# A banded-attention layer on one core: the value products of two head pairs in one accumulation of sixteen key groups, in place of six and ten groups added up

## The chip, the cores and the metric

The kernel runs on one core of a Trainium2 chip. The metric is device time in microseconds (us), lower is better; before the change it is 2551.93 us, the median of three runs (2550.58 to 2551.99).

The names of the engines follow the profile: PE is the matrix engine, PEld its weight loads, DVE, ACT and POOL are the vector, scalar and general engines, SP and ACT issue the transfers.

## The reference, cut to what matters

Two layers of a block with a convolution branch and a banded attention branch, then a recurrent block. In each layer the change touches only the product of probabilities and values inside the attention (16 query heads of 64, 4 key heads, 512 positions, blocks of 128 queries that see their own block and both neighbours, at most 128 positions away):

```python
s = jnp.einsum('bqkgd,bskd->bkgqs', qb, kb) * scale + bias_band
...
pr = (e / denom[..., None]).astype(vb.dtype)
return jnp.einsum('bkgqs,bskd->bqkgd', pr, vb)
...
yb = _window_attention(q, k, v, bias_band, sink[i]) * jax.nn.silu(b_z)
h = h + jnp.concatenate([ya, yb], axis=-1) @ w_out[i]
```

## The kernel before, in words

Nearly all of the work is weight matmuls. A weight matrix streams from memory in 450 units of 128 x 1024 numbers into a ring of four buffers (`raw`). ACT rounds each unit into `WH` (`prep`, `high`), POOL subtracts to get the low part `WL`, and PE multiplies every 128 x 128 tile three times with 512 columns (`three`: high by high, high by low, low by high). The three instructions L1577, L1578 and L1579 are called a dense triple below. They are fp32r matmuls; each is one weight load and one matmul in the trace.

Each of the two layers has a stage called Z here, in which PE works through the two gate matrices `a_z` and `b_z` (32 units, 256 dense triples) and has the attention pushed in between. The stage is written out as `Z_STEPS` = 26 steps by the table `Z_CUTS`: steps 0 and 25 hold 8 dense triples, the others 10. All engines run the same list of 26 steps, each with its own part of the work, and semaphores tie them together:

- PE, after the dense triples of step n: value products where n asks for them, then, where n is a multiple of 3, the scores of head pair t = n/3 (`scores`, 32 small matmuls at L1772).
- DVE, step 3t: takes the scores from PSUM (L1170, eight reductions, `scores_taken`); step 3t+1: `finish`, the reciprocals; step 3t+2: `block_turns`, transposes the probabilities into `TX` and the tile at the front of `H` (`pt_ready`).
- ACT, step 3t: the exponentials; step 3t+2: the scaling by the reciprocals (`norms`, L709).

The value products work on two head pairs at once (a "pair" in the code's `values(pair, part)`, four of them in a layer; t = 2·pair and 2·pair+1). Keys stand in 16 groups of 32. The matmuls of one key group are eight: four query quarters i by two heads hh, each with 32 rows of keys, 64 columns of values and 32 to 96 queries for each of two t. They are fp32 matmuls (32 x 64 tiles); each is two weight loads and two matmuls in the trace, so four instructions, where a dense matmul is two. They accumulate in the four PSUM banks `att`, `stat`, `tr0` and `tr1` (`VALUE_BANKS`). The scores of the blocks b = 2, 0 and 3 use these banks too.

Before the change a pair is done in two insertions: `values(pair, 0)` with six key groups (48 matmuls) at the end of steps 6, 12, 18 and 24, and `values(pair, 1)` with ten key groups (80 matmuls) at the end of steps 7, 13, 19 and 25. After the first, DVE (`att_out`, L1195) and ACT (`far_out`, L701) copy two banks each into `H`; after the second, DVE adds the four banks to what was copied (`att_add`, L1202). In steps 6, 12 and 18 the scores of the next t follow right behind the first insertion, and those of the blocks 2 and 0 wait there for the copies (`att_ready`, `att_far`), since they write the same banks.

The Z stage is followed by the output product OUT (`pair_unit`, L1601 to L1607), whose input tiles 0 to 7 come from the convolution and 8 to 15 from the attention times the gate (`silu`, `xhigh`, `xlow`).

PE's program between the loops is written out: the Z stage of one layer is some 5050 instructions in a row, with no loop in it.

Of the kernel before, what the change touches and what calls it, by code (L numbers as in the profile page):

```python
# [23 lines left out]
CT = WC // P  # L24
DH = 64
HQ, HKV, GQ = 16, 4, 4
# [3 lines left out]
NB = S // BLK  # L30
# [41 lines left out]

BLOCKS = (1, 2, 0, 3)
Z_STEPS = 3 * CT + 2
Z_CUTS = [0, 8] + [8 + 30 * t + k for t in range(CT) for k in (10, 20, 30)] + [256]
UNITS_AT = [[u for u in range(Z_U) if Z_CUTS[s] <= u * UT + UT - 1 < Z_CUTS[s + 1]] for s in range(Z_STEPS)]
assert Z_CUTS[-1] == Z_U * UT
# [58 lines left out]
def value_steps(i):  # L136

    def seen(k):
        near = [b for b in range(NB) if abs(4 * b + i - k) <= 4]
        return k, near[0], near[-1] + 1  # L140

    return [[seen((i + s) % GROUPS_OF) for s in some] for some in ((12, 0, 1, 4, 5, 6), (9, 2, 3, 7, 8, 10, 11, 13, 14, 15))]


def queries_of(kb):
# [5 lines left out]
def build(nc, x, pin, lvec, vec2, relb, onehot, band, eye, w, out):  # L151
# [4 lines left out]
    with ctx:  # L156
# [222 lines left out]
        def _(sp):  # L379
# [62 lines left out]
            for ly in range(DEPTH):  # L442
                u0 = ly * LAYER_U
                if ly:
                    sp.wait_ge(hsum_ready, ly * NT + NT)
                    sp.dma_start(lv[:, :], lvec[ly]).then_inc(lv_in, 16)
                units(u0, 4, 8)
                if ly == 0:
                    sp.wait_ge(line_ready, 1)
                    sp.dma_start(line_dram.ap(), T[0:HQ, 2 * S:3 * S]).then_inc(line_out, 16)  # L450
                    sp.wait_ge(line_out, 16)
                    sp.dma_start(bias_dram, bass.AP(line_dram, P - 1, [[S, HQ], [-1, P], [1, 3 * BLK]])).then_inc(line_out, 16)
                units(u0, 8, 12)
                sp.wait_ge(line_out, 32)
                load_bias(0)
                units(u0, 12, Z0 + NB)
                for t in range(1, CT):

                    sp.wait_ge(scores_taken, ly * (2 * PAIRS) + 2 * NB * t)
                    load_bias(t)  # L460
                    if t < CT - 1:
                        units(u0, Z0 + NB * t, Z0 + NB * (t + 1))
                pair_units(u0, OUT0 - RING, OUT0)
                pair_units(u0, OUT0, OUT0 + RING)
                sp.wait_ge(y_ready, ly * NT + NT)
                for c in range(4):
                    if c == 2:
                        pair_units(u0, OUT0 + RING, OUT0 + 8)
                        sp.wait_ge(xl_ready, ly * (3 * NT) + 2 * NT)
                    if ly:  # L470
                        sp.wait_ge(h_out[c], ly * 16)
                    h_dma(c, False, ly == 0)
                sp.wait_ge(pv_done, ly * CT + CT)
                sp.dma_start(praw, pin[bass.ds(ly, 1)].rearrange("a p n -> (a p) n")).then_inc(p_in, 16)

                pair_units(u0, OUT0 + 8, PE0 - RING)
                units(u0, PE0 - RING, PG0 + 12)
                for c in range(4):
                    sp.wait_ge(h_ready, ly * NT + 4 * (c + 1))
                    h_dma(c, True)  # L480
                    if c < 2:
                        units(u0, PG0 + 12 + 8 * c, PG0 + 20 + 8 * c)
                    elif c == 2:
                        pair_units(u0, LAYER_U - RING, LAYER_U)
                        units(u0, LAYER_U, LAYER_U + RING)
# [65 lines left out]
        def _(act):  # L551
# [80 lines left out]
            for ly in range(DEPTH):  # L632
# [63 lines left out]

                def far_out(pair):

                    act.wait_ge(pv_done, ly * CT + (2 * pair + 1))
                    for i in (1, 3):  # L700
                        act.activation(att_part(pair, i), value_bank(i), ACT.Copy).then_inc(att_far, 1)  # L701

# [8 lines left out]
                def value_copies(g):  # L711

                    if g:
                        act.wait_ge(pv_done, ly * CT + CT // 2)
                    else:
                        act.wait_ge(v_out, ly * 16 + 16)
                    for i in range(4):
                        act.dma_start(Y[i * QB:(i + 1) * QB, value_part(0):value_part(GROUPS_OF)].rearrange("p (k c) -> p k c", c=P),
                                      bass.AP(v_dram, g * P, [[2 * P, QB], [QB * 2 * P, GROUPS_OF], [1, P]])).then_inc(vr_in[g], 16)
# [6 lines left out]
                for n, ended in enumerate(UNITS_AT):  # L726
# [4 lines left out]
                    for u in ended:  # L731
# [6 lines left out]
                        elif u // 2 < CT:  # L738
                            act.wait_ge(ln_ready, ly * CT + (u // 2 + 1))
                            act.activation(tl(T, 5), tl(Y, u // 2), ACT.Tanh).then_inc(ln_th, 1)  # L740
                    if n % 6 == 0 and n:
                        far_out(n // 6 - 1)
                    if n == Z_STEPS - 2:
                        act.wait_ge(y_ready, ly * NT + CT)
                        for t in range(CT):
# [227 lines left out]
        def _(dve):  # L973
# [56 lines left out]
            for ly in range(DEPTH):  # L1030
# [149 lines left out]
                def block_turns(t):  # L1180
                    base = ly * (2 * PAIRS) + 2 * NB * t
                    if t >= 2:
                        dve.wait_ge(pv_done, ly * CT + t // 2 * 2)
                    for c, b in enumerate(BLOCKS):
                        for hh in range(2):
                            dve.wait_ge(probs_ready, base + 2 * c + hh + 1)
# [3 lines left out]
                            last.then_inc(pt_ready, 1)  # L1190

                def att_out(pair):
                    dve.wait_ge(pv_done, ly * CT + (2 * pair + 1))
                    for i in (0, 2):
                        dve.tensor_copy(att_part(pair, i), value_bank(i)).then_inc(att_ready, 1)  # L1195

                def att_add(pair):
                    dve.wait_ge(pv_done, ly * CT + (2 * pair + 2))
                    dve.wait_ge(att_ready, 6 * (ly * CT // 2 + pair) + 2)
                    dve.wait_ge(att_far, 2 * (ly * CT // 2 + pair + 1))  # L1200
                    for i in range(4):
                        dve.tensor_tensor(att_part(pair, i), att_part(pair, i), value_bank(i), ALU.add).then_inc(att_ready, 1)  # L1202

                def silu(j):

                    dve.wait_ge(z_th, ly * NT + (j + 1))
                    did(stt(tl(T, j % 2), tl(T, 2 + j % 2), 1.0, tl(T, j % 2), ALU.add, ALU.mult))
                    if j >= CT:
                        dve.wait_ge(att_ready, 6 * (ly * CT // 2 + (j - CT) // 2 + 1))
                    settle()  # L1210
                    y = tl(Y, j) if j < CT else tl(H, QT + j - CT)
                    dve.tensor_tensor(y, y, tl(T, j % 2), ALU.mult).then_inc(y_ready, 1)
# [1 line left out]
                for n, ended in enumerate(UNITS_AT):  # L1214
                    for u in ended:
# [6 lines left out]
                        else:  # L1222
# [1 line left out]
                                swish(j)  # L1224
                            taken(Z0 + 2 * j + 2)
                            stt(tl(T, j % 2), G[j % 2][:, :], 0.5, rs[:, :], ALU.mult, ALU.mult).then_inc(tile_out, 1)
                    if n % 6 == 0 and n:
                        att_out(n // 6 - 1)
                    if n == Z_STEPS - 2:
                        for t in range(CT):  # L1230
                            xlow(t, tl(Y, t), x0 + (NT + t + 1))
                    if n % 6 == 1 and n > 1:
                        att_add(n // 6 - 1)
                    if n // 3 < CT:
                        (scores, finish, block_turns)[n % 3](n // 3)

# [336 lines left out]
        def _(pe):  # L1573
# [121 lines left out]
            for ly in range(DEPTH):  # L1695
# [57 lines left out]
                def scores(t):  # L1753
                    for b in BLOCKS:
                        if b == 0 and t == 0:
                            pe.wait_ge(v_ready, ly * 2 + 2)
                        elif b == 1 and t:
                            pe.wait_ge(scores_taken, ly * (2 * PAIRS) + 2 * NB * t)
                        elif b == 2 and t >= 2 and t % 2 == 0:
                            pe.wait_ge(att_ready, 6 * (ly * CT // 2 + t // 2 - 1) + 1)  # L1760
                            pe.wait_ge(att_far, 2 * (ly * CT // 2 + t // 2 - 1) + 1)
                        elif b == 0 and t >= 2 and t % 2 == 0:
                            pe.wait_ge(att_ready, 6 * (ly * CT // 2 + t // 2 - 1) + 2)
                            pe.wait_ge(att_far, 2 * (ly * CT // 2 + t // 2))
                        elif b == 2 and t >= 2:
                            pe.wait_ge(att_ready, 6 * (ly * CT // 2 + t // 2))
                        for hh in range(2):
                            r = slice(hh * DH, (hh + 1) * DH)
                            for c in range(4):
# [3 lines left out]
                                                 tl(H, KT + t // GQ)[r, k0:k1], start=True, stop=True)  # L1773
                            last.then_inc(scores_done, 1)

                def values(pair, part):
                    t = 2 * pair
                    if part == 0:
                        pe.wait_ge(pt_ready, ly * (2 * PAIRS) + 2 * NB * (t + 2))
                        if t % GQ == 0:  # L1780
                            pe.wait_ge(vr_in[t // GQ], 64 * (ly + 1))
                    else:
                        pe.wait_ge(scores_taken, ly * (2 * PAIRS) + 2 * NB * min(CT, t + 3))
                        pe.wait_ge(att_ready, 6 * (ly * CT // 2 + pair) + 2)
                        pe.wait_ge(att_far, 2 * (ly * CT // 2 + pair + 1))
                    for n, each in enumerate(zip(*(value_steps(i)[part] for i in range(4)))):
                        for i, (k, b0, b1) in enumerate(each):
                            rows = slice(i * QB, (i + 1) * QB)
                            c = value_part(k)
                            for hh in range(2):  # L1790
                                to = VALUE_BANKS[i][hh * DH:(hh + 1) * DH, 0:2 * BLK].rearrange("p (t c) -> p t c", t=2)
                                last = pe.matmul(to[:, :, b0 * QB:b1 * QB], Y[rows, c + hh * DH:c + (hh + 1) * DH],  # L1792
                                                 turned(hh, k, b0, b1)[rows, :, :], start=n == 0, stop=n == (5, 9)[part])
                    last.then_inc(pv_done, 1)


                for n in range(Z_STEPS):
                    for kt in range(Z_CUTS[n], Z_CUTS[n + 1]):
# [8 lines left out]
                            last.then_inc(w_used, 1)  # L1807
                        if kt == 2:
                            turn_values()
                    if n % 6 < 2 and n >= 6:  # L1810
                        values(n // 6 - 1, n % 6)
                    if n % 3 == 0 and n // 3 < CT:
                        scores(n // 3)

# [195 lines left out]
```

## Time and profile before

| what | value |
|---|---|
| median of three runs | 2551.93 us |
| the profiled execution: span | 2549.6 us |
| runs beyond that span (starting and ending the program) | 2.3 us |
| PE busy | 2543.0 us |
| DVE, ACT, POOL busy | 1323.9, 981.9, 1417.0 us |
| Z stage of layer 1 / layer 2 on PE, about | 260 to 524 us / 1147 to 1411 us |
| granted TensorE clock, mean | 1.000 |

The profile's rows of matmuls overlap, since matmuls are pipelined and their ends are modelled. The time that something costs on PE is therefore read from start to start: in a run of dense matmuls they start every 0.227 us, and an insertion costs what lies between the start of the last dense matmul ahead of it and the first one behind it, less that 0.227 us.

### The profile page before, as it was taken

The numbers are of one execution on the slowest core, as the hardware profiler recorded it, in microseconds if no ns is written. First come the engines' busy times: TensorE is split into PE (matmuls) and PEld (weight loads), VectorE is DVE, ScalarE is ACT, GpSimd is POOL, SyncE is SP. The second block draws the span as 40 slices with busy tenths as digits, with TensorE's granted clock in tenths as the row PEclk, the third lists the DMA queues.
The fourth block names the chain that finished last, engine by engine and source line by source line (L and its number), as shares of the span: only waits on it lengthen the run. The fifth ranks groups of instructions, "written<-read, shape, count | busy, mean of one in ns | idle before, by whom it ended". The sixth has DMA issues, their size and how long they took to land.

```text
span 2549.6 us, 38612 instructions
## 1 busy us (share of the span) xinstructions
PE 2543.0 (100%) x13968; PEld 2092.2 (82%) x13968; DVE 1323.9 (52%) x2230; ACT 981.9 (39%) x1516; POOL 1417.0 (56%) x1812
## 2 busy tenths in 40 slices
PE   9999999999999999999999999999999999999999
PEld 7888888888888888888888888888888888888887
DVE  7877766530062387777664301634654655522622
ACT  6222365532262341223655312634322666323521
POOL 6555545455565555555444455555666767655554
PEclk9999999999999999999999999999999999999999
DMA  7333243242333333223333432333333323422322
GB/s 259 102 99 97 92 127 113 96 154 94 99 105 127 115 118 98 98 99 99 111 113 103 158 99 91 99 132 114 109 99 125 99 99 99 140 94 96 99 92 106
DMA packets 87617, 284.79 MB, mean 112 GB/s; under 512 B 8592, under 2 KB 24720, under 8 KB 84432
## 3 DMA queue, kind: packets, MB, share of 16 engines
q1 hardware_dynamic: 77856, 277.89, 32.8%
q10 hardware_dynamic: 9648, 5.36, 1.0%
q8 instruction: 75, 1.23, 0.2%
q14 instruction: 38, 0.31, 0.0%
HBM read 269.55 MB, written 16.81 MB: 112 GB/s over the span
## 4 chain that ended last, share of the span: by engine, by line
PE 100%; DVE 0%; issue 0%; ACT 0%; DVEq 0%
PE acc L1577 19%; PE acc L1579 19%; PE acc L1578 19%; PE sc L1579 6%; PE sc L1578 6%; PE sc L1577 6%; PE sc L1601 3%; PE sc L1603 3%; PE acc L1607 3%; PE acc L1603 3%; PE sc L1607 3%; PE acc L1601 3%; PE tr L1577 1%; PE tr L1579 1%; PE tr L1578 1%; PE att L1792 1%
## 5 line engine op out<-in xcount | busy, mean ns | idle before, releaser
L525 POOL TENSOR_TENSOR WL<-raw,WH 128x256 fp32r<-128x256 f32 x1792 | 1402.2, 817 | 1101.8 <-ACT WH L554 1101.5
L554 ACT ACTIVATE WH<-raw 128x1024 fp32r<-128x1024 f32 x450 | 471.9, 1057 | 1172.2 <-PE acc L1579 652.6
L1577 PE MATMUL acc<-XH,WH 128*128 128x512 f32 x2128 | 831.0, 390 | 0.0
L1578 PE MATMUL acc<-XL,WH 128*128 128x512 f32 x2128 | 828.4, 389 | 0.0
L1579 PE MATMUL acc<-XH,WL 128*128 128x512 f32 x2128 | 828.0, 389 | 0.0
L1577 PEld LDWEIGHTS acc<-XH,WH 128*128 128x128 f32 x2128 | 399.4, 188 | 87.2 <-issue 4.5
L1579 PEld LDWEIGHTS acc<-XH,WL 128*128 128x128 f32 x2128 | 399.4, 188 | 83.4
L1578 PEld LDWEIGHTS acc<-XL,WH 128*128 128x128 f32 x2128 | 399.4, 188 | 82.4
L1577 PE MATMUL sc<-XH,WH 128*128 128x512 f32 x640 | 249.0, 389 | 0.0
L1578 PE MATMUL sc<-XL,WH 128*128 128x512 f32 x640 | 249.0, 389 | 0.0
L1579 PE MATMUL sc<-XH,WL 128*128 128x512 f32 x640 | 249.0, 389 | 0.0
L981 DVE SCALAR_TENSOR_TENSOR Y<-tr,lv,Y 128x503 f32 (+13 forms) x240 | 175.4, 731 | 2.3 <-DVE T L1074 2.2
L981 DVE SCALAR_TENSOR_TENSOR T<-tr,lv,T 128x498 f32<-128x498 f32 (+6 forms) x224 | 163.5, 730 | 0.0
L981 DVE SCALAR_TENSOR_TENSOR T<-acc,rs 128x512 f32<-128x512 f32 (+1 forms) x78 | 53.1, 682 | 205.1 <-PE acc L1579 205.1
L1578 PEld LDWEIGHTS sc<-XL,WH 128*128 128x128 f32 x640 | 120.1, 188 | 25.0
L1579 PEld LDWEIGHTS sc<-XH,WL 128*128 128x128 f32 x640 | 120.1, 188 | 24.9
L1577 PEld LDWEIGHTS sc<-XH,WH 128*128 128x128 f32 x640 | 120.1, 188 | 24.9
L1248 DVE TENSOR_TENSOR H<-H,sc 128x512 f32 x16 | 10.3, 684 | 172.8 <-PE sc L1607 116.8
L1601 PE MATMUL sc<-XH,WH 128*128 128x512 f32 x320 | 98.7, 390 | 0.2
L1607 PE MATMUL acc<-XL,WH 128*128 128x512 f32 x320 | 98.6, 389 | 0.0
L1607 PE MATMUL sc<-XL,WH 128*128 128x512 f32 x320 | 98.6, 389 | 0.0
L1603 PE MATMUL sc<-XH,WL 128*128 128x512 f32 x320 | 98.5, 389 | 0.0
(290 smaller groups left out, 2970.1 us busy)
## 6 DMA issues: line engine op xcount, KB each, us to landing
raw<-in_w SPq DMA_DIRECT2D x450, 512.0 KB, 3.5
h_spill<-H SPq DMA_DIRECT2D x8, 1024.0 KB, 6.4
H<-h_spill SPq DMA_DIRECT2D x8, 1024.0 KB, 7.2
a<-bias_band SPq DMA_DIRECT2D x16, 384.0 KB, 3.9
H<-in_x SPq DMA_DIRECT2D x5, 1024.0 KB, 8.7
Y<-v_spill ACTq DMA_DIRECT2D x16, 256.0 KB, 5.7
bias_band<-bias_line SPq DMA_DIRECT2D x1, 3072.0 KB, 15.4
out<-H SPq DMA_DIRECT2D x3, 1024.0 KB, 8.3
```

The source lines that it names most:

```text
L525: part = pool.tensor_tensor(WL[:, c], raw[:, c], WH[:, c].bitcast(F), ALU.subtract)
L554: act.activation(WH[:, c], raw[:, c], ACT.Copy).then_inc(wh_ready, 1)
L981: return dve.scalar_tensor_tensor(out_, in0, scalar, in1, op0, op1)
L1248: dve.tensor_tensor(tl(H, t), tl(H, t), OUT_BANKS[j][:, :], ALU.add).then_inc(tile_out, 1)
L1577: pe.matmul(bank, WH[:, c], xh, start=first, stop=False)
L1578: pe.matmul(bank, WH[:, c], xl, start=False, stop=False)
L1579: return pe.matmul(bank, WL[:, c], xh, start=False, stop=last)
L1601: pe.matmul(two[b][:, :], WH[:, cols[b]], tl(XH, kt), start=first, stop=False)
L1603: pe.matmul(two[b][:, :], WL[:, cols[b]], tl(XH, kt), start=False, stop=False)
L1607: low = pe.matmul(two[b][:, :], WH[:, cols[b]], tl(XL, kt), start=False, stop=final)
L1792: last = pe.matmul(to[:, :, b0 * QB:b1 * QB], Y[rows, c + hh * DH:c + (hh + 1) * DH], turned(hh, k, b0, b1)[rows, :, :], start=n == 0, sto ...
```

## The change

Each pair is done in one insertion of sixteen key groups (128 matmuls) in one PSUM accumulation, at the end of step 7, 13, 19 and 24 (`VALUES_AT`). The adding of two parts (`att_add`, 16 DVE instructions in each layer) is gone; DVE and ACT copy two banks each, once, behind the whole insertion. The waits follow: `pv_done` counts once for each pair, the scores of the odd t wait for the copies (they are two steps behind the insertion), and the scores of the even t wait for none.

```diff
+VALUE_PAIRS = CT // 2
+VALUES_AT = {7: 0, 13: 1, 19: 2, Z_STEPS - 2: 3}
...
-    return [[seen((i + s) % GROUPS_OF) for s in some] for some in ((12, 0, 1, 4, 5, 6), (9, 2, 3, 7, 8, 10, 11, 13, 14, 15))]
+    return [seen((i + s) % GROUPS_OF) for s in (12, 0, *range(1, 12), 13, 14, 15)]
...
-                sp.wait_ge(pv_done, ly * CT + CT)
+                sp.wait_ge(pv_done, ly * VALUE_PAIRS + VALUE_PAIRS)
...
-                    if n % 6 == 0 and n:
-                        far_out(n // 6 - 1)
+                    if n in VALUES_AT:
+                        far_out(VALUES_AT[n])
...
-                def att_add(pair):
-                    dve.wait_ge(pv_done, ly * CT + (2 * pair + 2))
-                    dve.wait_ge(att_ready, 6 * (ly * CT // 2 + pair) + 2)
-                    dve.wait_ge(att_far, 2 * (ly * CT // 2 + pair + 1))
-                    for i in range(4):
-                        dve.tensor_tensor(att_part(pair, i), att_part(pair, i), value_bank(i), ALU.add).then_inc(att_ready, 1)
...
-                        elif b == 2 and t >= 2 and t % 2 == 0:
-                            pe.wait_ge(att_ready, 6 * (ly * CT // 2 + t // 2 - 1) + 1)
-                            pe.wait_ge(att_far, 2 * (ly * CT // 2 + t // 2 - 1) + 1)
-                        elif b == 0 and t >= 2 and t % 2 == 0:
-                            pe.wait_ge(att_ready, 6 * (ly * CT // 2 + t // 2 - 1) + 2)
-                            pe.wait_ge(att_far, 2 * (ly * CT // 2 + t // 2))
-                        elif b == 2 and t >= 2:
-                            pe.wait_ge(att_ready, 6 * (ly * CT // 2 + t // 2))
+                        elif b == 2 and t >= 3 and t % 2:
+                            pe.wait_ge(att_ready, 2 * (ly * VALUE_PAIRS + (t - 1) // 2))
+                            pe.wait_ge(att_far, 2 * (ly * VALUE_PAIRS + (t - 1) // 2))
...
-                def values(pair, part):
+                def values(pair):
                     t = 2 * pair
-                    if part == 0:
-                        pe.wait_ge(pt_ready, ly * (2 * PAIRS) + 2 * NB * (t + 2))
-                        if t % GQ == 0:
-                            pe.wait_ge(vr_in[t // GQ], 64 * (ly + 1))
-                    else:
-                        pe.wait_ge(scores_taken, ly * (2 * PAIRS) + 2 * NB * min(CT, t + 3))
-                        pe.wait_ge(att_ready, 6 * (ly * CT // 2 + pair) + 2)
-                        pe.wait_ge(att_far, 2 * (ly * CT // 2 + pair + 1))
-                    for n, each in enumerate(zip(*(value_steps(i)[part] for i in range(4)))):
+                    pe.wait_ge(pt_ready, ly * (2 * PAIRS) + 2 * NB * (t + 2))
+                    if t % GQ == 0:
+                        pe.wait_ge(vr_in[t // GQ], 64 * (ly + 1))
+                    pe.wait_ge(scores_taken, ly * (2 * PAIRS) + 2 * NB * min(CT, t + 3))
+                    for n, each in enumerate(zip(*(value_steps(i) for i in range(4)))):
...
-                    if n % 6 < 2 and n >= 6:
-                        values(n // 6 - 1, n % 6)
+                    if n in VALUES_AT:
+                        values(VALUES_AT[n])
                     if n % 3 == 0 and n // 3 < CT:
                         scores(n // 3)
```

PE at the end of step 6 of the first layer (`acc` is a dense accumulation, `att`, `stat`, `tr` and `sc` are PSUM banks, `TX` and `H` hold the turned probabilities, `Y` the values). Before:

```order
989 L1578 MATMUL acc<-XL,WH 128x512
990 L1579 MATMUL acc<-XH,WL 128x512
991 L1792 MATMUL att<-H,Y 64x2x64
992 L1792 MATMUL att<-TX_56,Y 64x2x64
993 L1792 MATMUL stat<-H,Y 64x2x64
```

After (the line numbers of the changed file are smaller: the scores stand at L1761, the value products at L1777):

```order
989 L1572 MATMUL acc<-XL,WH 128x512
990 L1573 MATMUL acc<-XH,WL 128x512
991 L1761 MATMUL sc<-H 32x288 x8
992 L1761 MATMUL att<-H 32x288 x4
993 L1761 MATMUL stat<-H 32x288 x4
```

The 48 value products between the dense triples and the scores have left step 6; they now stand in step 7, in one row with the 80 that were there.

DVE in steps 6 and 7 of the same layer. Before, the copies (L1195) stand ahead of the taking of the scores (L1170), and four additions (L1202) ahead of `finish` (L1176):

```order
427 L981 SCALAR_TENSOR_TENSOR T<-acc,rs 128x512
428 L1195 COPY H<-att 128x8x32
429 L1195 COPY H<-tr 128x8x32
430 L1170 ISA H,sm<-sc,a,lv 128x384
...
449 L1148 TENSOR_SCALAR Y<-Y,lv 128x512
450 L1202 TENSOR_TENSOR H<-H,att 128x8x32
451 L1202 TENSOR_TENSOR H<-H,stat 128x8x32
452 L1202 TENSOR_TENSOR H<-H,tr 128x8x32 x2
453 L1176 TENSOR_TENSOR sm<-sm 128x8
```

After:

```order
427 L983 SCALAR_TENSOR_TENSOR T<-acc,rs 128x512
428 L1172 ISA H,sm<-sc,a,lv 128x384
...
447 L1150 TENSOR_SCALAR Y<-Y,lv 128x512
448 L1197 COPY H<-att 128x8x32
449 L1197 COPY H<-tr 128x8x32
450 L1178 TENSOR_TENSOR sm<-sm 128x8
```

The two copies have moved from ahead of the scores of step 6 to the place of the additions in step 7, and the additions are gone. ACT's two copies move in the same way, from ahead of the exponentials of step 6 to ahead of the scaling of step 8.

## Rows read from the trace of the kernel before

**Rows 1.** The page: span, and PE's busy time.

```profile
span 2549.6 us, 38612 instructions
PE 2543.0 (100%) x13968; PEld 2092.2 (82%) x13968; DVE 1323.9 (52%) x2230; ACT 981.9 (39%) x1516; POOL 1417.0 (56%) x1812
```

**Rows 2.** The waits of PE's matmuls, whole span: us in total, times, longest.

```profile
PE tr L1772 <- issue: 0.2, 1, 0.2
```

**Rows 3.** Timeline of PE, step 6 of layer 1: start us, us, instruction.

```profile
365.27 0.39 PE L1579 MATMUL acc<-XH,WL 128*128 128x512 f32 x1
...
369.27 0.50 PE L1577 MATMUL acc<-XH,WH 128*128 128x512 f32 x1
```

**Rows 4.** Timeline of PE, step 7 of layer 1.

```profile
375.97 0.39 PE L1579 MATMUL acc<-XH,WL 128*128 128x512 f32 x1
...
378.68 0.50 PE L1577 MATMUL acc<-XH,WH 128*128 128x512 f32 x1
379.01 0.39 PE L1578 MATMUL acc<-XL,WH 128*128 128x512 f32 x1
```

**Rows 5.** Timeline of PE, step 9 of layer 1: scores alone.

```profile
392.19 0.39 PE L1579 MATMUL acc<-XH,WL 128*128 128x512 f32 x1
...
394.34 0.50 PE L1577 MATMUL acc<-XH,WH 128*128 128x512 f32 x1
```

**Rows 6.** Timeline of PE, steps 24 and 25 of layer 1, and OUT's first matmul.

```profile
513.51 0.39 PE L1579 MATMUL acc<-XH,WL 128*128 128x512 f32 x1
...
515.52 0.50 PE L1577 MATMUL acc<-XH,WH 128*128 128x512 f32 x1
...
520.91 0.39 PE L1579 MATMUL acc<-XH,WL 128*128 128x512 f32 x1
...
523.75 0.70 PE L1601 MATMUL sc<-XH,WH 128*128 128x512 f32 x2
```

**Rows 7.** Busy time in a stretch, PE alone: step 7's value products.

```profile
376.29:378.53 2.24, 2.24 (x160) 1.00 0.03 7
```

**Rows 8.** The waits of PE's weight loads, whole span.

```profile
PEld att L1772 <- DVE H L1195: 2.6, 6, 0.4
```

**Rows 9.** Timeline of PE, step 18 of layer 2; in brackets the idle time ahead.

```profile
1350.37 0.39 PE L1579 MATMUL acc<-XH,WL 128*128 128x512 f32 x1
1350.69 0.32 PE L1792 MATMUL att<-H,Y 32*64 32x128 f32 x1
...
1354.61 0.57 PE L1772 MATMUL tr<-H 64*32 64x256 f32 x7 [0.21 <-issue]
1355.11 0.50 PE L1577 MATMUL acc<-XH,WH 128*128 128x512 f32 x1
```

**Rows 10.** The waits of PE's weight loads, 1352 to 1356 us.

```profile
PEld tr L1772 <- issue: 0.5, 1, 0.5
```

**Rows 11.** Busy time and instructions by engine, steps 4 to 25 of layer 1, and a loop ahead.

```profile
316.00:524.00 208.00, 207.93 (x2306) 167.73 (x2305) 126.99 (x368) 122.16 (x283) 100.25 (x128) 1.00 0.36 108
140.00:260.00 120.00, 120.00 (x531) 99.34 (x531) 89.96 (x137) 25.63 (x27) 64.10 (x89) 1.00 0.30 97
```

**Rows 12.** Transfers by queue, 316 to 524 us: packets, MB, share of 16 engines.

```profile
q8 instruction: 18, 0.29, 0.6%
```

**Rows 13.** Transfers, 1350.6 to 1354.6 us: GB/s in 40 slices of 0.1 us, and queue 8.

```profile
GB/s 0 0 0 0 0 0 0 0 0 0 0 0 164 0 0 0 0 0 0 0 0 0 0 0 0 164 0 41 287 0 123 410 123 328 451 246 573 410 246 655
...
q8 instruction: 1, 0.02, 2.1%
```

**Rows 14.** Transfers, 1311.2 to 1315.2 us: GB/s in 40 slices of 0.1 us.

```profile
GB/s 0 0 164 0 0 0 0 0 0 0 0 0 0 0 0 0 0 0 0 0 0 0 0 0 0 0 0 0 0 0 0 0 0 0 0 0 0 164 0 0
```

**Rows 15.** Transfers by queue, 140 to 260 us: the only one that moved code.

```profile
q14 instruction: 1, 0.01, 0.0%
```

**Rows 16.** Timeline of DVE: the last score taken in step 6, low parts for OUT.

```profile
372.04 0.08 DVE L1170 DVE_READ_ACCUMULATOR2_ANT sm<- 128x1 f32 x1
...
529.52 4.89 DVE L981 SCALAR_TENSOR_TENSOR XL<-H,XH 128x512 fp32r<-128x512 f32 x8
```

More of the change, by code:

```diff
@@ L697, in far_out @@
                 def far_out(pair):
-                    act.wait_ge(pv_done, ly * CT + (2 * pair + 1))
+                    act.wait_ge(pv_done, ly * VALUE_PAIRS + (pair + 1))
                     for i in (1, 3):
@@ L713, in value_copies @@
                     if g:
-                        act.wait_ge(pv_done, ly * CT + CT // 2)
+                        act.wait_ge(pv_done, ly * VALUE_PAIRS + 2)
                     else:
@@ L1182, in block_turns @@
                     if t >= 2:
-                        dve.wait_ge(pv_done, ly * CT + t // 2 * 2)
+                        dve.wait_ge(pv_done, ly * VALUE_PAIRS + t // 2)
                     for c, b in enumerate(BLOCKS):
@@ L1192, in att_out @@
                 def att_out(pair):
-                    dve.wait_ge(pv_done, ly * CT + (2 * pair + 1))
+                    dve.wait_ge(pv_done, ly * VALUE_PAIRS + (pair + 1))
                     for i in (0, 2):
                         dve.tensor_copy(att_part(pair, i), value_bank(i)).then_inc(att_ready, 1)
-                def att_add(pair):
-                    dve.wait_ge(pv_done, ly * CT + (2 * pair + 2))
-                    dve.wait_ge(att_ready, 6 * (ly * CT // 2 + pair) + 2)
-                    dve.wait_ge(att_far, 2 * (ly * CT // 2 + pair + 1))
-                    for i in range(4):
-                        dve.tensor_tensor(att_part(pair, i), att_part(pair, i), value_bank(i), ALU.add).then_inc(att_ready, 1)
                 def silu(j):
@@ L1208, in silu @@
                     if j >= CT:
-                        dve.wait_ge(att_ready, 6 * (ly * CT // 2 + (j - CT) // 2 + 1))
+                        dve.wait_ge(att_ready, 2 * (ly * VALUE_PAIRS + (j - CT) // 2 + 1))
+                        dve.wait_ge(att_far, 2 * (ly * VALUE_PAIRS + (j - CT) // 2 + 1))
                     settle()
@@ L1226, in _ @@
                             stt(tl(T, j % 2), G[j % 2][:, :], 0.5, rs[:, :], ALU.mult, ALU.mult).then_inc(tile_out, 1)
-                    if n % 6 == 0 and n:
-                        att_out(n // 6 - 1)
+                    if n in VALUES_AT:
+                        att_out(VALUES_AT[n])
                     if n == Z_STEPS - 2:
@@ L1231, in _ @@
                             xlow(t, tl(Y, t), x0 + (NT + t + 1))
-                    if n % 6 == 1 and n > 1:
-                        att_add(n // 6 - 1)
                     if n // 3 < CT:
@@ L1792, in values @@
                                 last = pe.matmul(to[:, :, b0 * QB:b1 * QB], Y[rows, c + hh * DH:c + (hh + 1) * DH],
-                                                 turned(hh, k, b0, b1)[rows, :, :], start=n == 0, stop=n == (5, 9)[part])
+                                                 turned(hh, k, b0, b1)[rows, :, :], start=n == 0, stop=n == GROUPS_OF - 1)
                     last.then_inc(pv_done, 1)
@@ L1809, in _ @@
                             turn_values()
-                    if n % 6 < 2 and n >= 6:
-                        values(n // 6 - 1, n % 6)
+                    if n in VALUES_AT:
+                        values(VALUES_AT[n])
                     if n % 3 == 0 and n // 3 < CT:
```

## The prediction

> **What bounds the kernel now.** I read the page first: PE is busy for 2543.0 of 2549.6 us [rows 1]. Then the waits of PE's matmuls: past the first two microseconds there is one in the whole span, of 0.2 us [rows 2]. So PE is the bound from end to end, and whatever DVE, ACT or POOL save is worth nothing by itself. Since busy matmul rows overlap, I then read the timeline of PE from start to start. Dense matmuls start every 0.227 us; an insertion shows as the longer stretch between the last dense start ahead of it and the first behind it. By rows these are 4.00 us in step 6 (48 value products, then 32 scores) [rows 3], 2.71 in step 7 (80 value products) [rows 4], 2.15 in step 9 (scores alone) [rows 5], 2.01 and 2.84 in steps 24 and 25 (48 and 80 products, no scores) [rows 6]. The other layer and the other pairs repeat them within 0.06 us, with one exception: step 18 of layer 2 takes 4.74 where its five fellows take 4.00 [rows 9].
>
> **The insertions, put together.** The change leaves every matmul on PE, so the first term is how the insertions' edges change. The 80 products of step 7 are 160 matmul records and as many weight loads, 320 instructions in 2.24 us, 7.0 ns each [rows 7]. The six groups of step 24 must then add between 192 x 7.0 ns = 1.34 us and their own 1.49 us (2.01 less an entry of about 0.32 and an exit of about 0.20, the entry and exit of rows 6 and 9); I take 1.42. An insertion of 128 products takes 2.71 + 1.42 = 4.13 us.
>
> Pairs 0 to 2 in each layer: before 4.00 + 2.71 = 6.71; after, scores alone in step 6 as in step 9, and the long insertion in step 7: 2.15 + 4.13 = 6.28. That saves 0.43 (0.36 to 0.51). Part of it is a real wait: weight loads of the scores sat six times, 2.6 us in all, until DVE's copies had emptied the bank [rows 8]; that wait is on the even t and goes. Six such pairs: 2.6 us. Step 18's excess of 4.74 - 4.00 = 0.74 us is gone from where it was.
>
> Pair 3: before 2.01 + 2.84 = 4.85, each with the dense step of 0.227 in it. After: 4.13, plus 0.23 for the plain step from Z's last dense matmul to OUT's first. One restart less saves another 0.11 (the second dense start behind an insertion comes after 0.33 in place of 0.227) [rows 4]. That is 0.60 in each layer, 1.2 in both. First term: 2.6 + 0.74 + 1.2 = 4.5 us less, 4.2 to 5.1.
>
> **What else moves, at nothing.** DVE's 16 additions in a layer go; they lay in DVE's idle time. The copies on DVE and ACT come a step later: behind them on DVE stands `finish`, on ACT `norms`, and both stood behind the additions before, which were longer. The odd scores wait for the copies two steps after them, some 13 us. The long insertion waits in one place for what the two waited for before; the latest is `scores_taken` of step 6: DVE is through at 372.12, PE needs it at 376.29 [rows 4, 16], 4.2 us of cover, and DVE starts on the scores earlier now. At the end OUT starts 2.6 us sooner after Z's last matmul; the low parts of tiles 8 to 15, begun at 529.52 [rows 16], are needed 10.9 us (48 dense matmuls) into OUT, at about 534, and come earlier too, with the additions gone. SP's load of `praw` only gets its release earlier.
>
> **The second term: PE's own code.** The exception in step 18 is a pause of 0.5 us in the middle of the scores, which waited for "issue": for nothing that the profile shows [rows 9, 10]. No semaphore stands there. What does happen there is code loading. In the written-out Z stage 2306 + 2305 instructions of PE ran while queue 8 moved 18 packets of 16 KB [rows 11, 12]: one for every 256 instructions. I counted the program's instructions (two for a dense matmul, four for an fp32 one, one for a wait): the pause stands in front of the 310th instruction of that insertion. If a block of 256 begins there, the one before began 53 instructions in, at about 1350.69 + 53 x 7 ns = 1351.08. The packet of code starts at 1351.8 to 1351.9 and takes 2.1% of 16 engines over 4 us, 1.34 us [rows 13]; PE goes on at 1354.61. Read so: entering a block asks for the next one, and the next one is there 3.53 us after PE got to the boundary. Here the values and scores between needed only 3.0, hence the pause.
>
> The same count puts a second boundary into just two other insertions of before, both in layer 2: steps 6 and 13, where the first boundary lies 19 and 37 instructions in. PE's queue is filled ahead, so those were asked for before the insertion began: step 13's packet starts at 1311.4 to 1311.5, half a microsecond ahead of its first product, and there is no pause [rows 14]. All three cases fit.
>
> Now the change: 128 products are 512 instructions, two blocks, so every new insertion holds two boundaries, and 256 instructions of products last only 256 x 7.0 ns = 1.79 us. By the count of the changed program they lie at 25 and 281, 171 and 427, 61 and 317, 140 and 396 in layer 1; 92 and 348, 238 and 494, 128 and 384, 207 and 463 in layer 2. The first of the eight is like step 13, no pause. In the other seven the block comes 3.30 us after the first boundary (3.53, with the mean packet of 0.6% x 16 x 208 / 18 = 1.11 us [rows 12] in place of 1.34), and PE wants it after 1.79: a pause of 1.5 us. The pause of 0.53 cost step 18 0.74 in all, so I add 0.1 for the restart: 1.6. Bounds: nothing, if the block is there anyway; 2.1, with the long packet and the whole restart (3.53 - 1.79 + 0.2 = 1.94, and some more where a packet starts late). Since the observed pause is the same event with more cover, I take 1.6: 7 x 1.6 = 11.2 us.
>
> The Trainium skill (Runtime: NRT & Kernel Launch, section Instruction fetch mechanics) says that code comes in blocks of 16 KiB, 256 instructions, which the trace bears out. It also says that the next block is fetched while the current one runs and that the cost of a crossing is mostly hidden, and it gives PE 128 KiB. By "mostly hidden" the sum would end at the first term alone.
>
> **Sum.** 11.2 - 4.5 = +6.7 us: the profiled execution would go from 2549.6 to 2556.3, the median from 2551.93 to 2558.6 (the 2.3 us between them stay).
>
> **The rivals.**
> A, the forecast: pauses in seven insertions, +6.7 us; with pauses of 1.0 to 2.1 us, +2.5 to +10.2, so 2554.4 to 2562.1.
> B, faster: blocks are asked for further ahead than one, step 18's pause was something else, and the first term stands alone: 2547.4. For it: in a loop 531 + 531 instructions run for 120 us [rows 11] while queue 8 moves nothing [rows 15], so the store holds more than two blocks; room for more ahead is there. Against it: then nothing explains a pause at just the distance of one block, and its absence where the block was asked for early. It decides if a block comes within 1.8 us of its boundary, or is there already.
> C, much slower: the long insertion waits as a whole, because `scores_taken` comes late. Price: 1 us for each microsecond by which DVE's last reduction falls behind the insertion, in six insertions; from a slip of 4.2 us on [rows 4, 16]. With a wait of 1 us each and A's pauses: +12.7, 2564.6. DVE's load falls, so there is little for it.
>
> **How the numbers follow.** A 0.77, B 0.18, C 0.05. 0.2% is 5.1 us, about what a measurement of this kernel can tell from no change. In A the sum passes +5.1 if the mean pause is over 1.37 us; I give that 7 in 10: slower 0.55, same 0.22. B lies at -4.5, mostly inside: same 0.13, faster 0.05. C is slower. Faster 0.05, same 0.35, slower 0.60. A's own range is 2554.4 to 2562.1 and holds about 0.72; to keep no more than 2 in 10 out the range has to reach B: 2547.0 to 2562.0.
>
> **What would show it.** Steps 6, 12 and 18 of the changed kernel: insertions of 2.15 us, with no wait for a copy. Steps 7, 13, 19 and 24: one of 4.1 us (step 7 of layer 1), and seven of about 5.7, with waits of "issue" of about 1.5 us in the middle of the products, and a code packet that ends about 1.4 us ahead of each resumption. DVE has 32 instructions less. The forecast is wrong if those insertions are all 4.1 us (B), if the entry of an insertion is longer than 0.32 us (C), or if the pauses come out at places that the count does not give.

## The result, and the profile after

The changed kernel takes 2558.04 us (median of 9 runs, 2556.31 to 2558.77), the kernel before 2551.23 beside it (9 runs, 2550.58 to 2552.07): a ratio of 1.0025, 95% interval 1.0015 to 1.0034. The difference is 6.8 us; 6.7 was forecast, and a median of 2558.6. The profiled execution spans 2555.9 us against 2549.6, 6.3 us more, at a mean granted clock of 1.00.

First the page of the changed kernel (busy time by engine), then the waits of its PE, us in total, times, longest:

```profile
span 2555.9 us, 38562 instructions
PE 2541.8 (99%) x13968; PEld 2093.1 (82%) x13968; DVE 1309.0 (51%) x2198; ACT 981.8 (38%) x1516; POOL 1412.4 (55%) x1812
```

```profile
PE stat L1777 <- issue: 4.7, 4, 1.3
PE tr L1777 <- issue: 2.0, 2, 1.3
PE tr L1643 <- DVE Y L1000: 1.5, 1, 1.5
PE att L1777 <- issue: 0.9, 1, 0.9
PE acc L1572 <- issue: 0.2, 1, 0.2
```

PE's matmuls are as many as before and their busy time is 1.2 us less [rows 1], DVE has 32 instructions less, and yet the span is longer: the difference is time in which PE does nothing. Where before the waits of matmuls came to 0.2 us past the start [rows 2], there are now seven in the value products (L1777), 7.6 us together, and all are waits for "issue", so for nothing that the profile shows. (The one for DVE's `Y`, of 1.5 us, lies in the first microseconds, as before.)

The scores of step 6, which now stand alone, in the timeline of PE (last dense start, first group of scores, first dense start):

```profile
365.40 0.39 PE L1573 MATMUL acc<-XH,WL 128*128 128x512 f32 x1
365.72 0.47 PE L1761 MATMUL sc<-H 64*32 64x288 f32 x8
...
367.55 0.50 PE L1571 MATMUL acc<-XH,WH 128*128 128x512 f32 x1
```

From 365.40 to 367.55 is 2.15 us, where [rows 3] had 4.00: the scores are like those of step 9 [rows 5]. Then one of the long insertions, step 13 of layer 1, with the last products ahead of the pause and the first behind it:

```profile
423.77 0.39 PE L1573 MATMUL acc<-XH,WL 128*128 128x512 f32 x1
424.09 0.32 PE L1777 MATMUL att<-H,Y 32*64 32x128 f32 x1
...
427.27 0.22 PE L1777 MATMUL att<-TX,Y 32*64 32x64 f32 x1
...
428.85 0.27 PE L1777 MATMUL stat<-H,Y 32*64 32x64 f32 x1 [1.35 <-issue]
...
429.53 0.51 PE L1571 MATMUL acc<-XH,WH 128*128 128x512 f32 x1
```

And the transfers from 424.6 to 428.6 us (40 slices of 0.1 us, then queue 8):

```profile
GB/s 0 0 0 0 0 0 0 0 0 0 0 0 0 0 0 0 164 0 0 0 0 0 0 0 0 0 0 0 0 0 0 0 328 164 0 82 123 164 328 287
...
q8 instruction: 1, 0.02, 2.2%
```

The products run from 424.09, stop behind the one that starts at 427.27, and go on at 428.85, 1.58 us later. By the count of instructions the boundaries of this insertion are its 171st and its 427th; the one that starts at 428.85 is number 424 by the records. The packet of code is the lone 164 GB/s in the slice at 426.2. It takes 2.2% of 16 engines over 4 us, 1.4 us, so it ends at about 427.6, and PE goes on 1.2 us later.

The eight insertions, from the last dense start ahead to the first behind, worked out from the timeline of PE; the place of a pause is the number of the instruction behind it by the records, beside the boundary that was counted:

| layer, step | length, us | counted second boundary | pause in front of | from start to start there, us |
|---|---|---|---|---|
| 1, 7 | 4.14 | 281 | none | |
| 1, 13 | 5.76 | 427 | 424 | 1.58 |
| 1, 19 | 5.43 | 317 | 314 | 1.11 |
| 1, 24 | 5.61 | 396 | 392 | 1.37 |
| 2, 7 | 5.79 | 348 | 348 | 1.52 |
| 2, 13 | 5.72 | 494 | 494 | 1.54 |
| 2, 19 | 5.36 | 384 | 384 | 1.17 |
| 2, 24 | 5.32 | 463 | 462 | 1.18 |

In layer 2 the pauses stand at the counted place, to within one instruction; in layer 1 all three stand three or four instructions ahead of it. No record is missing (each insertion has its 256 matmuls and 256 weight loads), so my count is three or four too high in layer 1, and it is so in every kernel below in which a pause shows the place.

Step 7 of layer 1 was to have no pause inside and has none. But just behind it there is one that was not forecast. Here are the insertion's start and end, and two dense matmuls some 2 us later:

```profile
374.30 0.39 PE L1573 MATMUL acc<-XH,WL 128*128 128x512 f32 x1
...
378.44 0.50 PE L1571 MATMUL acc<-XH,WH 128*128 128x512 f32 x1
...
380.61 0.39 PE L1571 MATMUL acc<-XH,WH 128*128 128x512 f32 x1
381.22 0.39 PE L1572 MATMUL acc<-XL,WH 128*128 128x512 f32 x1 [0.22 <-issue]
```

From 380.61 to 381.22 is 0.61 us in place of 0.23, 0.39 lost. It stands at the eleventh dense matmul behind the insertion, some 21 instructions on by the records; the count, four too high here, puts a third boundary 25 instructions on (the 537th, 512 being the products).

### The profile page after: what moved, and what is told of

The parts are those of the page before. It is cut to its first block, busy times and chain, and to the rows that moved or that the text cites. A ratio compares the mean times of both kernels' runs of the same rounds, so it can differ in the third digit from the quotient of the medians.

```text
span 2555.9 us, 38562 instructions
## 1 busy us (share of the span) xinstructions
PE 2541.8 (99%) x13968; PEld 2093.1 (82%) x13968; DVE 1309.0 (51%) x2198; ACT 981.8 (38%) x1516; POOL 1412.4 (55%) x1812
## 3 DMA queue, kind: packets, MB, share of 16 engines
q10 hardware_dynamic: 9648, 5.36, 1.0%
## 4 chain that ended last, share of the span: by engine, by line
PE 99%; issue 0%; DVE 0%; ACT 0%; DVEq 0%
PE acc L1571 19%; PE acc L1572 19%; PE acc L1573 19%; PE sc L1571 6%; PE sc L1573 6%; PE sc L1572 6%; PE acc L1597 3%; PE sc L1595 3%; PE acc L1595 3%; PE sc L1597 3%; PE sc L1601 3%; PE acc L1601 3%; PE tr L1571 1%; PE tr L1573 1%; PE tr L1572 1%; PE tr L1777 1%
## 5 line engine op out<-in xcount | busy, mean ns | idle before, releaser
L1573 PE MATMUL acc<-XH,WL 128*128 128x512 f32 x2128 | 828.0, 389 | 0.0
L1597 PE MATMUL acc<-XH,WL 128*128 128x512 f32 x320 | 98.6, 389 | 0.0
```

Source lines behind the costliest of these rows:

```text
L1573: return pe.matmul(bank, WL[:, c], xh, start=False, stop=last)
L1597: pe.matmul(two[b][:, :], WL[:, cols[b]], tl(XH, kt), start=False, stop=False)
```

## The experiments

My theory, **code**: PE stops because the next 256 instructions of its program are not there; they are asked for when it enters a block, and come some 3.3 us later. It says that the boundaries' places decide, and nothing else about the products. Two rivals: **accumulation**, by which one accumulation of sixteen groups in a bank makes PE stop (the banks, or the time between first and last write); and **length**, by which 128 small fp32 matmuls in a row are too many, whatever the reason. The changed kernel differs from the one before in all three at once, and each could bring a pause of like size into seven insertions.

**Boundaries moved, nothing else.** 1204 instructions that only wait, for what is already there, stand between the dense triples, one to four at each, counted so that the first boundary of each of the eight insertions falls on its 27th instruction, close to where step 7 of layer 1 has it. `pads` spreads the number of `PADS` evenly over the triples ahead of the step named, and returns twice that number, since two waits go into one instruction (the profile counts 39766 instructions, 1204 more than the 38562 of the changed kernel).

```diff
+PADS = [{7: 254, 13: 146, 19: 146, 24: 79}, {7: 208, 13: 146, 19: 146, 24: 79}]
...
                             pe.wait_ge(wl_ready, u0 + (Z0 + v + 1))
...
+                        for _ in range(pads(ly, n, kt)):
+                            pe.wait_ge(wl_ready, u0 + (Z0 + v + 1))
```

> The changed kernel with satisfied waits of PE spread between the dense matmuls, so many that each of the eight insertions of 512 instructions has its first code boundary 27 instructions in (before: 25, 171, 61, 140, 92, 238, 128, 207). Theory 'code' (a block of 256 instructions is there 3.3 us after PE reaches the boundary ahead of it): the block for the second boundary is asked for some 2 us before the insertion starts, so no pause: eight insertions of 4.1 to 4.4 us, median about 2547.6. Rival 'accumulation' (sixteen key groups in one accumulation make PE pause) and rival 'length' (512 small instructions in a row overrun something, wherever the blocks begin): insertions of 5.3 to 5.8 us as now, median about 2558.

Measured: 2548.22 us (11 runs) against 2551.55, ratio 0.9989 (0.9980 to 0.9998), so 9.8 us below the changed kernel. Its page's first line, PE's waits, and step 13 of layer 1 in its timeline:

```profile
span 2546.5 us, 39766 instructions
```

```profile
PE tr L1658 <- DVE Y L1015: 1.5, 1, 1.5
PE acc L1588 <- issue: 0.3, 1, 0.3
```

```profile
423.95 0.39 PE L1588 MATMUL acc<-XH,WL 128*128 128x512 f32 x1
...
428.09 0.50 PE L1586 MATMUL acc<-XH,WH 128*128 128x512 f32 x1
```

The same products in the same accumulation last 4.14 us, and so do all eight (4.135 to 4.140). The waits inside are gone with 1204 instructions more. Accumulation and length both fall: nothing about the products had changed. What stays is 0.46 us behind step 7 of layer 1 and 0.17 behind step 7 of layer 2, third boundaries both.

**The insertion in two halves.** One accumulation still, but eight groups three triples ahead of the step's end and eight at its end, so that an insertion has 256 instructions.

```diff
+                        if n // 8 != half:
+                            continue
...
+                        if n in VALUES_AT and kt == Z_CUTS[n + 1] - 4:
+                            values(VALUES_AT[n], 0)
...
-                        values(VALUES_AT[n])
+                        values(VALUES_AT[n], 1)
```

> The changed kernel with each insertion cut into two of eight key groups (256 instructions each), three dense k-tiles apart, still one accumulation of sixteen groups. Theory 'code': two boundaries are 4 us apart now, no pauses; a second entry costs about 0.4 us for each of the eight, so 2558.0 - 10.4 + 3.2 = 2550.8. Rival 'length': no pauses either, the same time. Rival 'accumulation': the pauses of about 1.4 us stay, about 2561.

Measured: 2552.38 us (11 runs), ratio 1.0005 (0.9996 to 1.0014). Both halves of step 7 of layer 1:

```profile
372.63 0.39 PE L1573 MATMUL acc<-XH,WL 128*128 128x512 f32 x1
...
375.08 0.50 PE L1571 MATMUL acc<-XH,WH 128*128 128x512 f32 x1
...
377.03 0.39 PE L1573 MATMUL acc<-XH,WL 128*128 128x512 f32 x1
...
379.28 0.50 PE L1571 MATMUL acc<-XH,WH 128*128 128x512 f32 x1
```

2.45 and 2.25 us, with no pause; the other pairs repeat it, but for one second half of 2.44. Between the halves lie nine dense matmuls, 2 us, so two boundaries are now some 4 us apart, more than the 3.3 us that a block takes. The price is a second entry: 2.45 + 2.25, less the one dense step that the two lengths share twice (0.23), is 4.47 against 4.14, and the second restart of 0.11 [rows 4] comes on top. That is 0.44 for each of eight, 3.5 us; less the 0.6 us of pauses that the first experiment still has, and with the 0.2 of the one long second half, about 3.1. The span is 3.5 above that of the first experiment, and 0.3 of it lies ahead of the first Z stage. I had put the second entry at 0.4 and the total at 2550.8, 1.6 too low. Halving takes the pauses away, but gives back what joining the parts had won, and the result is that of the kernel before.

**Two accumulations in the long insertion.** The sixteen groups are in the order of before, six and then ten, each with its own start and stop; the sums of the first six groups are overwritten, so the output lacks them.

```diff
-    return [seen((i + s) % GROUPS_OF) for s in (12, 0, *range(1, 12), 13, 14, 15)]
+    return [seen((i + s) % GROUPS_OF) for s in (12, 0, 1, 4, 5, 6, 9, 2, 3, 7, 8, 10, 11, 13, 14, 15)]
...
-                    start=n == 0, stop=n == GROUPS_OF - 1)
+                    start=n in (0, 6), stop=n in (5, GROUPS_OF - 1))
```

> The changed kernel, one insertion of 512 instructions at the same places, but two accumulations in it (six groups, then a fresh start and ten; the sums of the first six are lost, so this leaves out part of the value product). Theory 'code' and rival 'length': the same seven pauses at the same places, within 0.5 us each, total within 1.5 us of the changed kernel. Rival 'accumulation': no pauses, about 2548.

One run: 2558.89 us, span 2557.1. PE's waits:

```profile
PE stat L1777 <- issue: 5.4, 4, 1.5
PE tr L1777 <- issue: 2.1, 2, 1.2
PE att L1777 <- issue: 1.4, 1, 1.4
```

There are as many waits as in the changed kernel, in the same seven insertions (5.61 to 5.90 us; step 7 of layer 1 again 4.14). One of them, step 19 of layer 2, is 0.54 us longer than there, just over the 0.5 that I had allowed. An accumulation in two parts stops as one in a single part does, which is the other half of the case against that rival.

**Eight places of the boundary in one kernel.** Other numbers in `PADS` put the first boundary on instruction 0, 10, 20 and 34 of the insertions of layer 1, and 42, 50, 60 and 80 of layer 2, by the count. By the theory, the pause begins when the first boundary lies further in than PE's queue is filled ahead.

```diff
-PADS = [{7: 254, 13: 146, 19: 146, 24: 79}, {7: 208, 13: 146, 19: 146, 24: 79}]
+PADS = [{7: 25, 13: 136, 19: 136, 24: 65}, {7: 200, 13: 138, 19: 136, 24: 59}]
```

> Satisfied waits again, but the first code boundary of the eight insertions set to 0, 10, 20, 34 (layer 1) and 42, 50, 60, 80 (layer 2) instructions in. Theory 'code', with PE's queue filled some 45 instructions ahead, gives pauses in the insertions of 0, 0, 0, 0.3 and 1.1, 1.5, 1.5, 1.5 us, and one of 1.4 and one of 0.4 us right behind the first two insertions, where their third boundary comes up too soon; sum 7.7, total about 2555. Rivals 'accumulation' and 'length': eight equal pauses of 1.2 to 1.7 us, about 2559.

One run: 2556.76 us, span 2555.0. The lengths in excess of 4.14 us, from the timeline of PE:

| first boundary at, by the count | 0 | 10 | 20 | 34 | 42 | 50 | 60 | 80 |
|---|---|---|---|---|---|---|---|---|
| excess inside, us | 3.41 | 0 | 0 | 0 | 0.31 | 1.34 | 1.20 | 1.48 |
| lost in the dense matmuls behind, us | 0 | 0.80 | 1.28 | 0 | 0 | 0 | 0 | 0 |

The step from no pause to the full one lies between 34 (some 30 in truth, layer 1) and 50. I had put it some eight instructions earlier. For 42, the 0.31 us stand in the weight loads ahead of instruction 298, the second boundary. The three pauses of layer 2's last insertions lie in front of instructions 306, 316 and 336, so at the second boundaries, which had moved there. At the other end the third boundary comes into play, and there the forecast was poor: I had expected 1.4 us lost behind the first insertion, 0.4 behind the second and nothing for the third, and measured 3.41 (inside), 0.80 and 1.28. So the sum is 9.8 us where 7.7 was forecast. Here is the timeline of PE around the third boundary where the first lies on 0 and the third so on 512 (508 by the records, so in front of the last product), and then the transfers from 378.9 to 380.9 us (40 slices of 0.05 us, then queue 8):

```profile
377.95 0.22 PE L1792 MATMUL tr<-H,Y 32*64 32x64 f32 x1
381.33 0.27 PE L1792 MATMUL tr<-TX,Y 32*64 32x64 f32 x2 [3.16 <-issue]
381.52 0.51 PE L1586 MATMUL acc<-XH,WH 128*128 128x512 f32 x1
```

```profile
GB/s 0 328 0 0 0 0 0 0 0 0 0 0 0 0 0 0 0 0 0 0 0 0 0 0 0 0 0 0 0 0 0 0 0 0 0 0 0 0 0 0
...
q8 instruction: 1, 0.02, 3.0%
```

This is the longest pause in the study, 3.38 us. The packet starts at 378.95, a microsecond after the start of the last product ahead of the pause, and takes 3.0% of 16 engines over 2 us, 0.96 us. The second boundary was passed at about 374.29 (the first product) + 256 x 7.2 ns = 376.1, so the packet starts 2.8 us behind it, where it was 0.65 to 1.0 in the seven insertions of the changed kernel. The time lost follows from the late start; why it is late stays open (below).

**The kernel before, made to pause.** The kernel before has no pause in its second insertions, the 80 products. Waits between its dense triples put the first boundary of the eight 80-product insertions on instruction 50 and the second on 306 of 320. The products, their parts and their order are those of before.

```diff
+PADS = [{7: 36, 13: 145, 19: 144, 25: 32}, {7: 253, 13: 145, 19: 144, 25: 32}]
...
+                        for _ in range(pads(ly, n, kt)):
+                            pe.wait_ge(wl_ready, u0 + (Z0 + v + 1))
```

> The kernel before, with nothing of the change, and satisfied waits of PE between the dense matmuls so that the first code boundary of its eight insertions of 80 value products (320 instructions, steps 7, 13, 19 and 25) lies 50 instructions in and the second at 306, where the block is not there yet; that of step 18 of layer 2, at 309 so far, moves to a place without a second boundary. Theory 'code': eight pauses of 1.2 to 1.6 us in front of the 306th instruction, step 18's pause gone: 2551.4 + 8 x 1.4 - 0.7 = about 2562, slower than the changed kernel. Rivals 'accumulation' and 'length': nothing here is longer than before, so no pauses and about 2551; also no pauses if the waits as such were what helped in the aligned kernel.

Measured: 2561.98 us (5 runs) against 2551.39, ratio 1.0042 (1.0028 to 1.0056). PE's waits:

```profile
PE tr L1807 <- issue: 4.6, 4, 1.5
PE stat L1807 <- issue: 4.3, 4, 1.2
```

Eight insertions that took 2.70 to 2.90 us now take 3.9 to 4.6, with pauses of 1.15 to 1.68 us in front of instructions 302 to 306. Together they are 11.0 us longer, while step 18 of layer 2 [rows 9] is back at 4.00, 0.74 less, since its boundary has moved too. So the old split is no protection in itself: the kernel that is 7 us faster becomes the slowest of the study by its code's place. Nor do the waits help by themselves: they stand here too.

**Boundaries on 31.** The 27 of the first experiment left two small pauses behind step 7. Four instructions fewer ahead of it move all boundaries to 31.

```diff
-PADS = [{7: 254, 13: 146, 19: 146, 24: 79}, {7: 208, 13: 146, 19: 146, 24: 79}]
+PADS = [{7: 250, 13: 146, 19: 146, 24: 79}, {7: 208, 13: 146, 19: 146, 24: 79}]
```

> As the aligned kernel, with the first boundary at 31 in place of 27: the pauses of 0.46 and 0.17 us that the aligned kernel still has right behind the insertions of step 7 (the third boundary, 27 instructions behind the insertion) have 0.45 us more cover and should be gone or under 0.1 us, with no pause inside an insertion; about 0.5 us less than the aligned kernel, which the times can hardly tell: 2547.7. If the first boundary is then too late, pauses of some tenths of a us appear in front of the 287th instruction instead.

Measured: 2547.84 us (11 runs) against 2551.39, ratio 0.9986 (0.9977 to 0.9995). What is left behind step 7 of layer 1, in the timeline of PE:

```profile
381.60 0.39 PE L1586 MATMUL acc<-XH,WH 128*128 128x512 f32 x1
382.28 0.39 PE L1587 MATMUL acc<-XL,WH 128*128 128x512 f32 x1 [0.29 <-issue]
```

The 0.17 us of layer 2 is gone; the other stays at 0.45 (0.68 between starts in place of 0.23) and has moved with its boundary, so half of what I expected came: its packet starts 0.40 us later than with the boundaries on 27 (5.31 us behind the insertion's start in place of 4.91), which eats up most of the 0.45 that was gained. This median is the lowest of the study, 3.5 us less than the kernel before and 10.2 less than the change alone; its 0.4 us below the first experiment are not clear of the runs' spread (2547.20 to 2548.29 here, 2547.40 to 2549.27 there).

## Why the prediction was right

**PE as the bound** held: nothing that DVE saved shows, and the difference is stretches of PE's timeline, to within some 0.2 us.

**The first term** was forecast at 4.5 us. The six pairs each went from 4.00 + 2.70 to 2.15 + 4.14 us, 0.41 saved (0.43 forecast); the waits of weight loads for DVE's copies [rows 8] have no row any more, and step 18's excess is gone. Pair 3 reads from the last dense start ahead of step 24's products to OUT's first matmul: 10.24 us in layer 1 (513.51 to 523.75 [rows 6]) and 10.29 in layer 2 before; after, less the pause, 9.75 (515.87 to 527.09, less 1.47) and 9.72 (1406.38 to 1417.28, less 1.18). That is 1.1 saved in both, where 1.2 was forecast. The pieces come to 4.3.

From the whole: the pauses in and behind the insertions come to 10.4 us and the span grew by 6.3, which leaves 4.1; and the kernel with its boundaries on 31 is 3.5 below the one before, with 0.45 still lost, so 4.0. The term was some 0.4 too large, half of it in the pieces and half without a place. It also lies just under the 4.2 to 5.1 that I gave; my own bounds for the six groups, 1.34 and 1.49 us, would have led to 4.0 to 5.2.

**The second term** was forecast at seven pauses, 11.2 us. All seven came, each within four instructions of its counted boundary, and the one that was to stay away stayed away. Their size was 10.0 us, 1.43 each in place of 1.6. From first boundary to resumption I measured 3.02 to 3.54 us, mean 3.29, where 3.30 was assumed from the one pause of before (53 x 7 ns behind 1350.69 is 1351.06 and not 1351.08, so it should have been 3.32). The difference is in the other two parts: 512 instructions take 4.14 - 0.32 - 0.15 = 3.67 us, so 256 take 1.84 rather than 1.79, and 3.29 - 1.84 = 1.45 already gives the measured excess without the 0.1 for a restart. The 0.39 behind step 7 of layer 1 belongs to the same mechanism, and my count stopped one boundary short of it.

Taken together, 10.4 - 4.1 = 6.3 against 11.2 - 4.5 = 6.7: both terms a little too large, in opposite directions. The 2558.04 lies in A's own range, 2554.4 to 2562.1; that the sum came out so close is in part luck. The step from span to median was 0.5 too large as well: the 2.3 us set one profiled execution against the median of three, while every run of these kernels with both times on record has 1.7 to 1.9 between them.

**Rival B** (no pauses) gave 2547.4 us. It was wrong for this kernel, but with the boundaries moved it is nearly what the chip does (2547.84). The rule that spoke for it, that crossing a block is mostly hidden (the Trainium skill, Runtime: NRT & Kernel Launch, section Instruction fetch mechanics), agrees with the dense part of this trace: 256 instructions are 128 dense matmuls there, 128 x 0.227 = 29 us, and no pause shows while a packet takes 3.3 us to come. In a run of small fp32 products 256 instructions last 1.84 us, and there the measurement decides against it.

**Rival C** (the whole insertion waiting for `scores_taken`) did not occur: the entry is 0.32 us (423.77 to 424.09), and no wait of PE names DVE in the insertions.

**What stays open.** The packet for a later boundary sometimes starts 2 to 3 us behind it, not 0.65 to 1.0; it does so in step 7 of layer 1 in the changed kernel and where the first boundary lies on 0 or 20, but not where it lies on 10 or 34; around the pause of 3.38 us the transfers were idle. That fits the pauses behind step 7 of layer 1 and the one of 3.38 us. There is one regularity: where PE passed the second boundary without a pause, the packet started 2.1 to 2.9 us behind it in steps 7 and 19, and 0.7 to 0.9 us behind it in steps 13 and 24, in both layers with the boundaries on 27 and on 31, and in layer 1 with them on 0, 10, 20 and 34. As far as these runs go, it depends on the step and not on the boundary's place; what in steps 7 and 19 holds the packet back, no run shows. Also open is how much code PE's store could hold ahead; the runs show only that in these stretches each pause ends on a packet that was asked for no more than one block ahead.

## What to carry to other kernels

Where an engine is the bound and runs through many short instructions, count them against blocks of 256: here a block came some 3.3 us after the boundary ahead of it, and a second boundary 1.8 us behind the first stopped PE for 1.0 to 1.7 us, unless the first lay within the first 30 or so instructions of the burst. The profile shows it only as a wait for "issue" without a semaphore and a 16 KB packet on the code queue. Joining two such bursts into one can so cost more than the entry it saves. Where the pause comes is set by how many instructions stand ahead, so a few satisfied waits in dense stretches can move the boundaries to the front of each burst, and any edit ahead of it moves them again.

## What the runs showed that I had not expected

In the kernel before made to pause, the granted TensorE clock fell once. Three windows of its PE (length in us, busy us and count, granted clock, DMA share, GB/s): the paused step 25 of layer 2, the 3.5 us behind it, and the stretch after.

```profile
1416.39:1421.20 4.81, 3.27 (x163) 1.00 0.07 26
```

```profile
1421.20:1424.70 3.50, 3.50 (x10) 0.51 0.07 13
```

```profile
1424.70:1430.00 5.30, 5.30 (x25) 1.00 0.91 302
```

The second window is at the lower of the two levels, 1.2 GHz: about eight dense matmuls of OUT start 0.43 us apart in place of 0.23, 1.6 us lost. Ahead of it PE had stopped for 1.68 us in the value products, the longest of that kernel's pauses, and had then gone straight from the last products to OUT. 11.0 - 0.74 + 1.6 is the 11.7 us by which its span grew (2561.3), to within 0.2. In two of the five executions of this kernel, the profiled one (2563.07 us) among them, the mean clock is 0.999; in the others, the median one too, it is 1.000. So the median of 2561.98, 10.6 us above the one before, hardly holds this loss. The other pauses of the study, the one of 3.38 us among them, were followed by a clock of 1.00, so what made this one different I can't say.

The second thing is that the same program can gain or lose 10 us, 0.4%, by 1204 instructions that do nothing but wait for what is there. They cost PE no time that shows: dense matmuls still start 0.22 to 0.23 us apart around them.
